# Two gate tiles moved from the RWKV steps into the sample attention's softmax

### What is the reference?

```python
h = rms_norm(x, p['norm_g'])
z = h @ p['w_in']
a_x, a_g, b_s, b_g, c_q, c_kv, c_pe, c_g, gate_logits = jnp.split(z, IN_SPLITS, axis=-1)
...
b_y, rw_S = rwkv7_mix(b_s, rw_prev, rw_S0, p)
...
o_c = attend(q, ckv, c_pe) * jax.nn.silu(c_g)
g_a, g_b, g_c = jnp.split(jax.nn.sigmoid(gate_logits), N_BRANCH, axis=-1)
merged = g_a * (o_a @ p['w_oa']) + g_b * (o_b @ p['w_ob']) + g_c * (o_c @ p['w_oc'])
y = x + merged @ p['w_out']
```

### Which lines change?

Gate tiles 0 and 1 are computed by TensorE in the sample attention, into the two PSUM banks that its transposes used, in four stretches: tile 0 ahead of the transpose of the maxima, tile 1 in slices of 2, 4 and 2 k-tiles. ScalarE writes their tanh into merged.sgb after the softmax's exponentials. The RWKV phase's list of pieces loses these two gated pieces, 38 remain, and the number of pieces in each step is kept except in steps 11 (one instead of two) and 15 (none instead of one). The first two entries of the list are now the two projected pieces of unit 0, and the third is gated tile 2, whose weights are in unit 1.

```diff
@@ -1841,6 +1841,7 @@
     m_ready, rl_ready, fold_set = p.sem("mrd"), p.sem("rlr"), p.sem("fds")
     PARITY = [slice(0, HQ), slice(HQ, P)]
     th_ready, gate_ready, stored = p.sem("thr"), p.sem("gtr"), p.sem("str")
+    first_gates, gates_tanh = p.sem("fgp"), p.sem("fga")
     tok = slice(T, T + NS)
     by_quarter = lambda pool: pool[0].rearrange("n (q s) r -> (n q) (s r)", q=4)
     ckv_pool, kpe_pool = by_quarter(A["cache_ckv"]), by_quarter(A["cache_kpe"])
@@ -1992,16 +1993,29 @@
                 nc.tensor.matmul(kn[page % 3], ckT[:, r, q], wuk[:], start=True, stop=True).then_inc(kn_done, 1)
                 last = nc.tensor.matmul(scp[r][:, q], ckT[:, r, q], qabs[:, 0], start=False, stop=(q == m - 1))
             last.then_inc(sc_done, 1)
+        def gate_tile(t, k0, k1):
+            weights = mw.take(unit_slot(0), KD + 4, 2 * P)[:, :, t * P:(t + 1) * P]
+            h = h_own.take(0, KD, GTOK)
+            for k in range(k0, k1):
+                last = nc.tensor.matmul((tc_bank, tk_bank)[t][:, 0:GTOK], weights[:, k], h[:, k], start=(k == 0), stop=(k == KD - 1))
+            if k1 == KD:
+                last.then_inc(first_gates, 1)
         turn(0)
         for g in range(NG):
             if g + 1 < NG:
                 turn(g + 1)
             products(g)
         pe.wait_ge(*outputs_done)
+        pe.wait_ge(mw.loaded, 32)
+        pe.wait_ge(h_own.loaded, 16)
+        pe.wait_ge(ct_copied, NG)
+        gate_tile(0, 0, KD)
         pe.wait_ge(mx_ready, 1)
         nc.tensor.transpose(mi[0:HQ, 0:P], mx[:], ident[:]).then_inc(mxT_done, 1)
+        gate_tile(1, 0, 2)
         pe.wait_ge(diag_ready, 1)
         nc.tensor.matmul(mi[:, 0:HQ], ones[0:HQ].broadcast_to([HQ, P]), diag[:], start=True, stop=True).then_inc(mb_done, 1)
+        gate_tile(1, 2, 6)
         pe.wait_ge(squared, NK)
         for i, (lo, hi) in enumerate(PIECES):
             pe.wait_ge(exp_ready, i + 1)
@@ -2013,6 +2027,7 @@
         for i in range(2):
             last = nc.tensor.matmul(kn[0][:, 0:HQ], ones[:].broadcast_to([P, P]), esum[:, i], start=(i == 0), stop=(i == 1))
         last.then_inc(l_done, 1)
+        gate_tile(1, 6, KD)
         pe.wait_ge(an_ready, 1)
         pe.wait_ge(fold_set, 1)
         nc.tensor.matmul(mi[:, 0:HQ], both[:], fold[:], start=True, stop=True).then_inc(anT_done, 1)
@@ -2057,6 +2072,11 @@
         for i, (lo, hi) in enumerate(PIECES):
             act.wait_ge(sub_ready, i + 1)
             nc.scalar.activation(sc[:, lo:hi], sc[:, lo:hi], ACT.Exp).then_inc(exp_ready, 1)
+        act.wait_ge(*outputs_done)
+        for t in range(2):
+            act.wait_ge(first_gates, t + 1)
+            nc.scalar.activation(merged.sgb[:, t], (tc_bank, tk_bank)[t][:, 0:GTOK], ACT.Tanh, scale=0.5).then_inc(gates_tanh, 1)
+        act.wait_ge(gates_tanh, 2)
 
     def vector(v):
         tt = nc.vector.tensor_tensor
@@ -2422,16 +2442,18 @@
             return c == LAST
 
         GATED, PROJECTED = range(2)
-        pieces = [(kind, t) for t in range(2 * KD) for kind in (GATED, PROJECTED)] + [(GATED, t) for t in range(2 * KD, 3 * KD)]
+        DONE = 2
+        pieces = [(kind, t) for t in range(2 * KD) for kind in (GATED, PROJECTED) if kind == PROJECTED or t >= DONE]
+        pieces += [(GATED, t) for t in range(2 * KD, 3 * KD)]
         NUNIT = 3 * KD // 2
-        gates_until = [sum(kind == GATED for kind, _ in pieces[:x]) for x in range(len(pieces) + 1)]
+        gates_until = [DONE + sum(kind == GATED for kind, _ in pieces[:x]) for x in range(len(pieces) + 1)]
         last_piece = {t // 2: x for x, (kind, t) in enumerate(pieces)}
         FIRST, SECOND = range(2)
         NSLOT = 6
         PAIRS_TWICE = (-1, 0, 1)
         PIECES_IN = {n: 4 for n in PAIRS_TWICE}
-        PIECES_IN.update({n: 2 for n in range(2, 12)})
-        PIECES_IN.update({n: 1 for n in range(12, 16)})
+        PIECES_IN.update({n: 2 for n in range(2, 11)})
+        PIECES_IN.update({n: 1 for n in range(11, 15)})
         PIECES_IN.update({16: 2, 17: 2})
         assert sum(PIECES_IN.values()) == len(pieces)
 
@@ -2729,8 +2751,7 @@
                     if k0 == 0:
                         pe.wait_ge(h_own.loaded, 16)
                         unit_loaded(pe, w)
-                        if t:
-                            bank_read(x)
+                        bank_read(x)
                     for k in range(k0, k1):
                         last = mm(M[:, 0:GTOK], weights[:, k], h[:, k], start=(k == 0), stop=(k == KD - 1))
                     if k1 == KD:
@@ -2742,7 +2763,9 @@
                     weights = mw.take(unit_slot(w), KD + 4, 2 * P)[:, :, side * P:(side + 1) * P]
                     if k0 == 0:
                         pe.wait_ge(branch_in, 48)
-                        bank_read(x)
+                        unit_loaded(pe, w)
+                        if x:
+                            bank_read(x)
                     for k in range(k0, k1):
                         last = mm(M[:, 0:GTOK], weights[:, KD + k], branch[:, t // KD, k], start=(k == 0), stop=(k == 3))
                     if k1 == 4:
@@ -3122,6 +3145,7 @@
             @block.scalar
             def _(act):
                 f = nc.scalar.activation
+                act.sem_inc(f_a, DONE)
                 act.dma_start(wa[:], wa_d[:, 2 * W:T].rearrange("p (c t) -> p c t", c=2)).then_inc(wa_in, 16)
                 act.wait_ge(par_pe, 1)
                 f(prm[:, 0:10].rearrange("p k q -> p (k q)"), Tb[1][:, 0:40], ACT.Copy).then_inc(prep, 1)
@@ -3408,7 +3432,7 @@
                         v.wait_ge(f_a, t + 1)
                         v.wait_ge(f_pe, x + 1)
                         dst = macc[:, t] if t < KD else sgb[:, t - KD]
-                        stt(out=dst, in0=sg[:], scalar=1.0, in1=M[:, 0:GTOK], op0=ALU.add, op1=ALU.mult).then_inc(f_v, 1)
+                        stt(out=dst, in0=sgb[:, t] if t < DONE else sg[:], scalar=1.0, in1=M[:, 0:GTOK], op0=ALU.add, op1=ALU.mult).then_inc(f_v, 1)
                         if t >= KD:
                             v.wait_ge(f_v, t + 1)
                             tt(macc[:, t - KD], macc[:, t - KD], sgb[:, t - KD], ALU.add).then_inc(f_add, 1)
```

More of the change, by code:

```diff
@@ L1781, with sample_attention @@
 HQ = H * TS
-def sample_attention(nc, A, O, p, ident, zT, qT, ocT, h_d, tables, ahead, mw, h_own, banks, room, outputs_done):
+def sample_attention(nc, A, O, p, ident, zT, qT, ocT, h_d, tables, ahead, mw, h_own, banks, room, outputs_done, merged):
     wuv = p.sb("wuv", [P, H * HD])
@@ L2135, in attention_phase @@
         s_sync, s_sync_end, s_gpsimd, s_tensor_setup, s_tensor, s_scalar, s_vector_setup, s_vector = sample_attention(
-            nc, A, O, p.part("s"), ident, zT, qT, ocT, h_d, tables, ahead, mw, h_own, banks, room, outputs_done)
+            nc, A, O, p.part("s"), ident, zT, qT, ocT, h_d, tables, ahead, mw, h_own, banks, room, outputs_done, merged)
         with nc.Block() as block:
```

### Where does the old version spend its time?

How to read it: one execution, slowest core, us unless ns; L and a number is a source line. 1 busy time by engine, 2 the same in 40 slices (tenths; PEclk the granted TensorE clock), 3 DMA queues, 4 the chain that set the end, 5 groups by cost and what they waited for, 6 DMA issues and landing times. The chain is left out here.

```text
span 1394.3 us, 29482 instructions; the slowest of 8 cores (1378.8 to 1394.3 us)
## 1 busy us (share of the span) xinstructions
PE 1244.0 (89%) x11917; PEld 889.5 (64%) x11917; DVE 702.0 (50%) x1431; ACT 537.3 (39%) x1091; POOL 378.5 (27%) x706
## 2 busy tenths in 40 slices
PE   4779999999899996996799996789999999999798
PEld 3545555777566775763366664567787787777673
DVE  4556454221433323966465566346566676655242
ACT  4424545101110103664345463355555555544110
POOL 3020000353734611210430000035354453533200
PEclk9989999999999997998699997899999999999999
DMA  8111001523333364332735030544443533432620
GB/s 236 60 31 34 20 15 50 148 75 113 87 99 106 121 147 154 98 106 62 176 120 119 5 113 1 170 108 109 114 120 66 125 85 69 104 85 48 214 68 32
DMA packets 213219, 132.91 MB, mean 95 GB/s; under 512 B 132490, under 2 KB 196529, under 8 KB 211963
## 3 DMA queue, kind: packets, MB, share of 16 engines
q1 hardware_dynamic: 210302, 125.58, 34.0%
q0 software_dynamic: 2640, 4.93, 1.1%
q10 hardware_dynamic: 144, 0.52, 0.1%
HBM read 99.67 MB, written 31.33 MB: 94 GB/s over the span
## 5 line engine op out<-in xcount | busy, mean ns | idle before, releaser
L457 PE MATMUL z_acc<-hT,z_wg 128*128 128x448 f32 (+1 forms) x464 | 160.7, 504 | 10.8 <-DVE z_xa L661 9.8
L457 PEld LDWEIGHTS z_acc<-hT,z_wg 128*128 128x128 f32 x464 | 89.7, 196 | 75.6 <-issue 68.3
L2735 PE MATMUL r_M<-h_own,mw 128*128 128x264 f32 x384 | 112.3, 430 | 5.0 <-issue 2.2
L2735 PEld LDWEIGHTS r_M<-h_own,mw 128*128 128x128 f32 x384 | 72.8, 204 | 21.4 <-issue 4.4
L2670 POOL TENSOR_TENSOR r_fine_p<-r_fine_xt,r_fine_g 64x14 f32<-64x14 f32 (+6 forms) x224 | 77.0, 344 | 17.6
L2672 POOL TENSOR_TENSOR r_fine_xt<-r_fine_xt,r_fine_p 64x14 f32<-64x14 f32 (+6 forms) x224 | 75.0, 335 | 17.6
L807 ACT ACTIVATE z_st<-z_acc 128x320 f32<-128x320 f32 (+4 forms) x36 | 15.0, 420 | 167.6 <-PE z_acc L616 88.3
L596 PE MATMUL z_acc<-hT,z_wg 128*128 128x264 f32 (+1 forms) x320 | 73.5, 388 | 2.8 <-DMA z_wg<-in_w_in 2.8
L1648 PE MATMUL a_S<-early 97*128 97x512 f32 (+1 forms) x128 | 70.9, 643 | 4.2 <-PEq L81 3.6
L2667 POOL TENSOR_TENSOR r_fine_xt<-r_fine_g,r_fine_id 64x256 f32<-64x256 f32 x16 | 14.0, 875 | 210.0 <-DMA r_fine_g<-fine_g_d 210.0
L596 PEld LDWEIGHTS z_acc<-hT,z_wg 128*128 128x128 f32 x320 | 60.5, 190 | 14.8 <-DMA z_wg<-in_w_in 4.1
(11 more groups left out here) (617 smaller groups left out, 2768.0 us busy)
## 6 DMA issues: line engine op xcount, KB each, us to landing
z_wg<-in_w_in SPq DMA_DIRECT2D x18, 1024.0 KB, 6.4
mw<-in_w_in SPq DMA_DIRECT2D x12, 1024.0 KB, 6.8
ra<-zT SPq DMA_DIRECT2D x32, 256.5 KB, 3.9
z_wg<-in_w_in SPq DMA_DIRECT2D x9, 512.0 KB, 4.9
v_d<-p_vb SPq DMA_DIRECT2D x16, 256.0 KB, 2.3
mg<-v_d SPq DMA_DIRECT2D x8, 512.0 KB, 8.6
fine_g_d<-r_GT SPq DMA_DIRECT2D x32, 128.0 KB, 2.9
r_Xt<-fine_xt_d SPq DMA_DIRECT2D x32, 128.0 KB, 3.4
```

Source lines behind the costliest of these rows:

```text
L457: last = nc.tensor.matmul(acc[c][:, 0:tn], wt[:, u, k], hT[:, k, t0:t0 + tn], start=(k == 0), stop=(k == KD - 1))
L2735: last = mm(M[:, 0:GTOK], weights[:, k], h[:, k], start=(k == 0), stop=(k == KD - 1))
```

### How fast was the old version?

| | before |
|---|---|
| median of 3 runs | 1408.2 us |
| the three runs | 1394.69, 1424.29, 1408.2 us |
| profiled execution, slowest core's time | 1396.31 us |
| its span in the profile | 1394.3 us |
| spans of the 8 cores | 1378.8 to 1394.3 us |
| PE / PEld busy | 89% / 64% |
| DVE / ACT / POOL busy | 50% / 39% / 27% |
| gated tiles of the RWKV phase (L2735) | 112.3 us busy, 384 matmul records |

### Did it help?

The edit cost 1.0% of the run time.

The kernel after took 1410.53 us (median of 18 runs) against 1396.05 us before (18 runs, taken side by side; the 1408.2 us at the top were three runs). The ratio is 1.0100, 95% interval 1.0079 to 1.0122: slower by 1%, 14.5 us.

The account below looks back on a forecast made before the run. Bounds: short VectorE and ScalarE steps at the attention's end, loads and a serial chain at the RWKV start. Terms -2 + 8 - 6 = 0 left the median before, 1408 us, range 1394 to 1422.

Parts of the forecast that it names:

- the first gated tile's 6.72 us: First RWKV step: this tile used to cover the branch load; the projected piece now waits instead, so little comes back.
- the LoRA products would wait for unit 1: First RWKV step: gated tile 2 moves ahead and needs weight unit 1, so in-order PE delays them about 10 us.
- The rival that the late load pushes back every later step: RWKV steps: later loads and fine inverses slip some 2 us in each of 18 steps, 1440 us; chance slower 0.03.
- The later saving: Two later RWKV steps have one gated tile fewer, each worth 2 to 4 us, 6 in all.
- The step that failed: RWKV start: LoRA products wait about 10 us, partly filled by next-step pieces; 5 to 11 us lost, 8 in the middle.
- the attention's gain: Attention's end: moved tiles fill PE gaps, its clock falls less and value products may shorten; 1 to 3 us gained.
- The value products: Attention's end: with PE kept busy, their 6.59 us may shorten.
- the sum -2 + 8 - 6: Whole kernel: attention gain, loss at the RWKV start and saving in two later steps add to 0.

### Why was the prediction wrong?

The prediction was 1408 us from a median of 1408, so no change, in a range of 1394 to 1422. Measured was a slowdown of 1.0% (1410.53 against 1396.05 us), clear of its interval. That 1410.53 us lies close to the 1408 forecast is luck: the median of the three runs before was 12 us above that of eighteen.

**The main cause.** In the first RWKV step the change lets gated tile 2, whose weights are in unit 1, come ahead of the LoRA products (the first matrix products of a chunk's inputs), the head of the first chunk's input chain. TensorE takes matmuls in order, so it stood for 13.29 us until unit 1 had landed, and the whole input chain of the first chunk stood behind it: from the attention's end to the LoRA products a core took 36.2 us instead of 18.1 (medians), and the first chunk began 13.9 us later, counted from the last score product. With only the load of unit 1 moved to the head of the step, 12.7 of these came back; the whole time of that kernel beside before stays open. With the first step's order and the pieces of the later steps put back and the moved tiles left in the attention, the time was 0.9963 of before (0.9887 to 1.0039).

The Trainium skill, PSUM — Partial Sum Buffer, Engine vs sequencer instructions, says that matmuls start and complete in program order, while a weight load may overlap matmuls in flight. The trace agrees on the order: the LoRA products started at 905.91, when the half tile that began at 902.12 was through.

**What held.** The mechanism was named. The projected piece would wait for the branch load and little of the first gated tile's 6.72 us would come back: it waited 8.40 us and began 11.8 us after the attention's store instead of 12.9. And the LoRA products would wait for unit 1. The rival that the late load pushes back every later step, by some 2 us each, did not come: from the first to the last chunk it was 371.9 us after and 373.4 before. (Its own sum, 18 steps of 2 us on 1408, is 1444 and not 1440.)

The later saving was put at 6 us for two steps with one gated tile fewer; the stages gave 1.5 and 5.1 us. That the sum fits is in part luck. The 1.5 lie within the scatter of the cores. Of the 5.1 us, 1.8 were also gained by the kernel with the first step's order and the late steps' pieces put back (115.6 against 117.4), so 3.3 go with the tile. The chain of waits of the kernel after shows that tile's place in a late step (start us, length us, what):

```profile
1286.62 0.93 PE r_Y L2891 x32
1287.56 0.74 issue
1288.30 2.08 PE r_G L2891 x64
```

Before, 1.98 us of a gated tile stood between the two kinds of matrix products here; now there is none, and 0.74 us in which the engine waited for nothing that the profile shows.

**The step that failed** is the size of the wait at the head of the RWKV phase: about 10 us for the LoRA products, partly filled by pieces of the next step, so 5 to 11 and in the middle 8 us lost. It was 18.1 us for the LoRA products. Of these 3.9 came back before the first chunk, which leaves 14.2. The 10 us were the distance from 885.84, where the LoRA products ran before, to 895.51, where gated tile 2 began before: they left the issue of unit 1 where it was and left out that the tile has to run as well. The row of the attention's store before, to set beside that of the kernel after (870.41):

```profile
868.25 0.37 SPq L1893 DMA_DIRECT2D ocT<-mw  x1
```

From this store to the LoRA products core 3 took 17.6 us before and 35.5 after. The 17.9 us between them are the 9.7 that the prediction counted and three terms that it took as nothing:

- 3.5 us: unit 1 was issued later, 21.3 us after the store (870.41 to 891.70) and not 17.8 (868.25 to 886.07). Both projected pieces now stand in front of the mix (the token shift) on VectorE, and before only one did, and SyncE issues unit 1 only after the mix. In addition TensorE had idled up to its first piece, which then ran at a granted clock of 0.50, in 3.86 us instead of the 2.02 of the piece behind it. With the mix put first the issue came after 14.9 us.
- 3.8 us: the first half of gated tile 2 runs ahead of the LoRA products. After the wait it too ran at 0.50, in 3.86 us against 2.05 for its second half.
- 1.0 us: from the issue of unit 1 to the start of gated tile 2 it was 10.4 us instead of 9.4. Unit 2 was issued 1.05 us behind unit 1, where before it was 5.6 us. That this is the reason is not shown: with the mix put first unit 2 came 6.3 us behind, and it was 9.8 us.

Nothing filled the wait either: TensorE was idle for all of its 13.29 us. The 3.9 us came back behind it, because gated tile 2 no longer stood between the LoRA products and the first chunk.

While both units were loading, the trace shows 340 to 388 GB/s. The Trainium skill, DMA: Bandwidth & Descriptors, Specifications, puts the HBM limit of a core at about 358 GB/s. The trace is near it, with its highest slice 8% above.

**A smaller miss** was the attention's gain, put at 1 to 3 us: it was 0.7 in the median. The timeline of the attention's end, kernel after, slowest core:

```profile
849.84 3.78 PE L2000 MATMUL a_tb<-h_own,mw 128*128 128x264 f32 x16
...
856.40 1.97 PE L2000 MATMUL a_tb<-h_own,mw 128*128 128x264 f32 x4
...
858.30 0.69 PE L2017 MATMUL a_ob<-s_diag,s_ones 64*128 64x64 f32 x2
...
858.92 3.85 PE L2000 MATMUL a_tb<-h_own,mw 128*128 128x264 f32 x8
...
862.70 3.93 PE L2023 MATMUL a_S<-s_ck,a_prT 128*64 128x128 f32 x66
...
867.05 1.11 PE L2000 MATMUL a_tb<-h_own,mw 128*128 128x264 f32 x4
```

The value products (L2023, before L2009) shrank from 6.59 to 3.93 us as forecast. But slices of tile 1 ran at half the clock on this core: two k-tiles took 1.97 us in front of the product that broadcasts the maximum, four took 3.85 us in front of the value products. So on this core the stretch took 20.0 us against 20.2. On cores where the clock stayed up the same slices took 1.06 and 2.05 us, and it took 17.7.

The forecast "no change" was the sum -2 + 8 - 6. By the stages it is -0.7 + 14.2 - 6.6, some 7 us slower; over the whole stretch from the last score product the mean of the cores grew by 9.7 us.

### What carries over to other kernels?

When pieces are taken off the head of an in-order engine's list, look at which weights or buffers the new head needs and when they are issued: a filler that was never awaited can become the wait in front of the critical chain. Follow the load's own releases as well (here projected pieces, mix, buffer, SyncE), since the moved work shifts them too. And a filler that only covered a load's latency gives little back when it goes (here 1.1 us of 6.72); issue that load earlier in the same change.

### What did the runs show that was not expected?

TensorE's clock in the softmax differs by core in one and the same execution. Core 5 of the kernel after had 1.00 from 850.2 to 862.5 us, and core 3 had 0.74 from 849.8 to 862.7, with the same program. The softmax then took 17.7 or 17.8 us on five cores and 19.9 or 20.0 on three. In the slice of two k-tiles the granted clock was 0.50 on core 3 (1.97 us) and 1.00 on core 5 (1.06 us), the levels of 1.2 and 2.4 GHz. The Trainium skill, TensorE: Matmul & The Clock Gate, What's actually happening, has the gate's two states at 1.2 and 2.4 GHz. The trace's durations agree with them.

The same gap filler can therefore run at either speed when the engine has just idled: on core 3 tile 0 was done in 3.78 us, PE idled 2.57 us, and the next slice ran at half speed and overran its gap. On core 5, after the same 3.78 and 2.57 us, it ran at full speed.
